# Attention heads of a mixer: transposes, copies, exponentials and maxima in another order

## The edit

On TensorE the two first transposes of a head come ahead of the first unit instead of behind it (except in head 3, which is as before). On ScalarE three exponentials come first, then two copies, then the last exponential and the last two copies; before, exponentials and copies alternated. On VectorE the first unit comes behind the third maximum instead of the second, and the second unit ahead of the inversion of the sums; in head 3 it comes ahead of the fourth maximum also.

```diff
@@ -830,9 +830,9 @@
                         scores(h + 1, 0)
                         scores(h + 1, 1)
                         scores(h + 1, 2)
-                    first_unit()
                     turn(h, 0)
                     turn(h, 1)
+                    first_unit()
                 if h < 7:
                     scores(h + 1, 3)
                 mix(h, 0)
@@ -1363,18 +1363,16 @@
                         turned(h, 1)
                         for t in range(3):
                             exponential(h + 1, t)
-                        turned(h, 2)
-                        exponential(h + 1, 3)
-                        turned(h, 3)
-                        return
-                    for t in range(2):
-                        exponential(h + 1, t)
-                        turned(h, t)
+                    else:
+                        for t in range(3):
+                            exponential(h + 1, t)
+                        turned(h, 0)
+                        turned(h, 1)
                     if between is not None:
                         between()
-                    for t in range(2, TT):
-                        exponential(h + 1, t)
-                        turned(h, t)
+                    exponential(h + 1, 3)
+                    turned(h, 2)
+                    turned(h, 3)
 
                 signal(0)
                 act.wait_ge(latent_ready, c.next(latent_ready))
@@ -1895,14 +1893,16 @@
                     if h == 3:
                         query_ropes()
                         first_unit()
-                    maximum(h + 1, 0)
-                    maximum(h + 1, 1)
+                    for t in range(3):
+                        maximum(h + 1, t)
                     if h != 3:
                         first_unit()
-                    maximum(h + 1, 2)
+                    if h == 3:
+                        second_unit()
                     maximum(h + 1, 3)
+                    if h != 3:
+                        second_unit()
                     invert_sums(h + 1)
-                    second_unit()
                     mixed(h)
 
                 def scale_tiles(srcs, at, by):
```

## The program it belongs to

```python
s = jnp.einsum('bqhd,bkhd->bhqk', qb, k)
p = jax.nn.softmax(s, axis=-1)
o = jnp.einsum('bhqk,bkhd->bqhd', p, v)
...
z = x1 * fft_long_conv(v, k[:, 0], bias_d[0])
return x2 * fft_long_conv(z, k[:, 1], bias_d[1])
```

## Where the time went without the edit

| | |
|---|---|
| measured, median of 3 | 3628.95 us (3622.47 to 3635.46) |
| profiled execution, own time | 3628.95 us |
| profiled execution, span | 3627.1 us |
| TensorE matmul busy | 3377.9 us, 93% |
| VectorE busy | 1784.0 us, 49% |
| ScalarE busy | 757.6 us, 21% |
| GpSimd busy | 1972.0 us, 54% |
| chain that ended last | PE 77%, DVE 15%, issue 4%, ACT 2% |

### Its profile

How to read it: one execution, slowest core, us unless ns; L and a number is a source line. 1 busy time by engine, 2 the same in 40 slices (tenths; PEclk the granted TensorE clock), 3 DMA queues, 4 the chain that set the end, 5 groups by cost and what they waited for, 6 DMA issues and landing times.

```text
span 3627.1 us, 45101 instructions
## 1 busy us (share of the span) xinstructions
PE 3377.9 (93%) x14544; PEld 2632.0 (73%) x14544; DVE 1784.0 (49%) x1990; ACT 757.6 (21%) x1269; POOL 1972.0 (54%) x1148
## 2 busy tenths in 40 slices
PE   6999998989999999998989999879988999999997
PEld 4888874468887788876447888667766777778886
DVE  6432167663312633237655331656668776853313
ACT  2110014422211111012442220111122222222201
POOL 4446654446665536657526666534444455666664
PEclk9999999999999999999999999989999999999999
DMA  4223330023333222331012333312222122233332
GB/s 137 70 76 93 94 109 12 12 62 95 98 93 116 92 60 87 93 110 53 12 29 87 96 95 94 103 51 69 69 62 63 59 70 70 87 91 96 98 93 75
DMA packets 77138, 284.07 MB, mean 78 GB/s; under 512 B 9350, under 2 KB 9734, under 8 KB 75848
## 3 DMA queue, kind: packets, MB, share of 16 engines
q1 hardware_dynamic: 74016, 268.84, 24.8%
q10 hardware_dynamic: 2984, 13.41, 1.1%
HBM read 280.12 MB, written 2.10 MB: 78 GB/s over the span
## 4 chain that ended last, share of the span: by engine, by line
PE 77%; DVE 15%; issue 4%; ACT 2%; DMA 1%; DVEq 0%; ACTq 0%; SPq 0%
PE bank L539 23%; PE bank L543 22%; PE bank L544 22%; PE bank L662 2%; DVE x_lo L1605 1%; PE bank L742 1%; PE bank L788 1%; PE bank L806 1%; PE bank L732 1%; DVE xbc L2070 1%; DVE short L1784 1%; DVE x L1625 1%; DVE scaled L1910 1%; DVE y L1835 1%; PE bank L1011 1%
## 5 line engine op out<-in xcount | busy, mean ns | idle before, releaser
L439 POOL TENSOR_SCALAR w_hi<-raw 128x1024 fp32r<-128x1024 f32 x504 | 553.8, 1099 | 1569.2 <-PE bank L539 1560.1
L442 POOL TENSOR_TENSOR w_lo<-raw,w_hi 128x1024 fp32r<-128x1024 f32 x504 | 1265.7, 2511 | 42.0
L539 PE MATMUL bank<-x_hi,w_hi 128*128 128x512 f32 x2896 | 1161.3, 401 | 84.0 <-DVE x_lo L1605 43.1
L543 PE MATMUL bank<-x_lo,w_hi 128*128 128x512 f32 x2896 | 1144.1, 395 | 0.0
L544 PE MATMUL bank<-x_hi,w_lo 128*128 128x512 f32 x2896 | 1143.9, 395 | 0.0
L539 PEld LDWEIGHTS bank<-x_hi,w_hi 128*128 128x128 f32 x2896 | 555.0, 192 | 229.0 <-issue 97.4
L543 PEld LDWEIGHTS bank<-x_lo,w_hi 128*128 128x128 f32 x2896 | 554.4, 191 | 118.9 <-issue 4.9
L544 PEld LDWEIGHTS bank<-x_hi,w_lo 128*128 128x128 f32 x2896 | 553.6, 191 | 118.7
L544 PE MATMUL bank<-hidden_hi,w_lo 128*128 (+1 forms) x880 | 347.6, 395 | 0.0
L539 PE MATMUL bank<-hidden_hi,w_hi 128*128 (+1 forms) x880 | 347.6, 395 | 0.0
L543 PE MATMUL bank<-hidden_lo,w_hi 128*128 (+1 forms) x880 | 347.6, 395 | 0.0
(11 more groups left out here) (323 smaller groups left out, 3456.7 us busy)
## 6 DMA issues: line engine op xcount, KB each, us to landing
raw<-in_w SPq DMA_DIRECT2D x504, 512.0 KB, 3.6
dft<-in_dft ACTq DMA_DIRECT2D x2, 2048.0 KB
x<-in_x SPq DMA_DIRECT2D x2, 1024.0 KB, 6.9
filt_cos<-in_dft ACTq DMA_DIRECT2D x2, 1024.0 KB
filt_sin<-in_dft ACTq DMA_DIRECT2D x2, 1024.0 KB
out<-x SPq DMA_DIRECT2D x4, 512.0 KB, 2.6
mask<-in_mask ACTq DMA_DIRECT2D x1, 1536.0 KB, 6.7
sel<-in_sel ACTq DMA_DIRECT2D x1, 768.0 KB, 4.4
```

The costliest lines, as they stand in the source:

```text
L439: nc.gpsimd.tensor_scalar(w_hi[:, s % 2, :], raw[:, s, :], 1.0, 0.0, ALU.mult, ALU.add).then_inc(w_rounded, 1)
L442: nc.gpsimd.tensor_tensor(w_lo[:, s % 2, :], raw[:, s, :], w_hi[:, s % 2, :].bitcast(F32), ALU.subtract).then_inc(w_split, 1)
L539: first = nc.tensor.matmul(out, hi_w, hi, start=start, stop=False)
L543: nc.tensor.matmul(out, hi_w, lo, start=False, stop=False)
```

## Expected

TensorE sets the pace in the mixer's attention, broken by waits for copied transposes; only waits move. Per layer 7.5 + 2.5 + 1.5 - 1.3 = 10.2, twice 20 us, less one for overlapping copies: 3648 us, range 3634 to 3661.

## Timing with the edit

New time over old: 1.0121, so slower.

The changed kernel took 3672.34 us in the median (3671.11 to 3678.79), against 3630.01 us for the kernel before in the same comparison: a ratio of 1.0121, 95% interval 1.0100 to 1.0144, so 42 us slower. The profiled execution took 3670.76 us, its span is 3668.9 us. No instruction was added: both profiles have 45101.

A forecast was written before the change was run, and what follows sets the result against it.

The forecast's parts named there:

- the largest term: Head 3 of the mixer's attention: the mix waits for product, maximum, exponential and copy, released some 7.5 us later per layer.
- Head 3: Spectrum product ahead of the last maximum on VectorE delays the mix some 7.5 us; slack in head 4 hides little.
- heads 4 to 6: Together about 0: the last maximum is nearer, the transposes now stand ahead of the convolution.
- Head 2: Like head 0, first copy behind the third exponential, but without slow taps: about +1.5 us per layer.
- Head 0: First copy follows the third exponential, so a mix starts later: some 2.5 us by the end of the head.
- Head 1: One maximum instead of two ahead of the last copy after the convolution's update: about 1.3 us of waits goes.
- Its case for a time no slower than before: Six heads save 1.3 us each (16 us, both layers), head 3's wait absorbs head 4's (7 us): 3624; same 0.17, faster 0.05.

## Looking back

### Why the prediction had the direction and the largest term right, and half the size

The prediction said 3648 us, with a range of 3634 to 3661; 3672 us were measured, a loss of 42 us instead of 18. It forecast about 10 us per layer in the attention of the mixer; measured were 21.3 and 19.0 us. It failed on a wait in head 6 that it put at zero, on the slower clock behind the waits, for which it had no term, and on head 2, which it made too small.

**The main cause.** VectorE's second unit of a head now stands ahead of softmax work that other engines wait for. That edit alone, made in the kernel before, cost 31 of the 42 us in the median, and in the profiles 26.0 of the 40.3 us that the attention stretches grew by. In head 3 the spectrum product, which can only begin when TensorE's frequencies are done, stands ahead of the last row maximum; maximum, exponential and copies follow in a row, and TensorE waits 7.45 us for its last two mixes. In head 6 the centring stands ahead of the inversion of the sums, and scaling, squares and sums wait. The second part of the loss is ScalarE's order, in head 2 above all. With head 3, head 6 and ScalarE's order put back, the kernel took 3635.0 us against 3632.6 before.

**Head 3: the wait right, the total by luck.** The prediction followed the chain product, maximum, exponential, copy, and gave 7.5 us; the mix waited 7.45 us. That the head became 7.3 us longer in the first layer is partly chance: the two mixes behind the wait took 1.7 us more at the lower clock, which the prediction left out, and an earlier wait, of a score for an exponential, was 2.0 us shorter (2.23 instead of 4.23). In the second layer the head became 8.8 us longer. With this order alone put back, the wait vanished and the two stretches of attention took 21 us less.

**Head 6: the step that failed.** The prediction put heads 4 to 6 at zero together, and named only the last maximum and the transposes there. The diff moves the second unit ahead of the inversion in every head but 3, and head 6 has one. The profile before showed what stands behind it: the scaling at 712.49, and the squares at 714.96, on which TensorE already waited 0.90 us. The wait became 4.13 us, and the part from head 6 to the output projection 5.1 and 4.8 us longer. With this one order put back it fell to 31.7 us in both layers, against 31.5 before.

**Head 2: right in kind, too small.** The prediction took 1.5 us for the first copy behind the third exponential. The wait was 2.59 us in the first layer, and transposes and the second mix behind it ran at the lower clock (the mix 1.97 us instead of 1.07): the head took 4.3 us more. In the second layer it waited 2.74 us, the work behind ran at full clock, and the head took 2.9 us more. With ScalarE's old order the wait was gone and the head took 16.5 us in both layers, against 16.3 before.

**Head 0: near in size, wrong in mechanism.** It was to lose 2.5 us through a mix waiting for a copy. It lost 4.6 and 1.6 us; the mix found its copies ready. The transposes, now ahead of the transform, waited 1.91 us for the scaled probabilities, and the transform took 5.63 us where it had taken 3.60 (in the second layer 1.50 us of waiting and a transform at full clock). The predicted wait (1.87 us) came only when TensorE's old order was restored. So TensorE's new order hides the wait that ScalarE's new order makes here, and puts one of its own in its place. That the sizes lie near the forecast is chance.

**Head 1: gain too large.** 1.3 us was forecast, 0.3 us came. The gain is there when ScalarE's order is put back: the head then took 13.5 us in both layers, 1.2 less than the 14.7 of before, though the transposes still stood ahead of the transform. In the changed kernel the third copy stands behind the fourth exponential, and a mix waited 1.24 us for it; with ScalarE's old order the head's one wait for a copy was 0.30 us. The prediction counted ScalarE's order as a cost in heads 0 and 2, and not in head 1.

**The clock: left out.** Every term of the sum was a wait; none held the slower matmuls behind it. The granted clock of the two stretches fell from 0.96 to 0.90 and 0.93, and TensorE was busy 12.4 us longer on the same matmuls: nearly a third of the 40 us. The profile before had the price in it: behind the 4.2 us wait in head 3, one score took 2.05 us instead of 1.02.

```profile
654.31 2.05 PE L788 MATMUL bank<-mla_k,mla_q 96*128 96x512 f32 x2 [4.23 <-ACT probs L1330]
```

The Trainium skill, on its page "TensorE: Matmul & The Clock Gate", section "HAM oscillation — how this bites in real kernels", describes a matmul loop in which each long wait for data lowers the clock, so that the work behind it starts cold. The trace agrees for the two long waits of the first layer: behind 7.45 us two mixes took 3.64 us instead of 1.93, and behind 4.13 us the sums took 3.65 instead of 1.96. Behind the shorter waits the clock fell in some places and not in others.

**Smaller slips in the prediction.** It put the attention of a layer at about 110 us; the stretch took 152.7 and 149.6 us, but no term rested on it. Its case for a time no slower than before gives 3621 us from its own terms (15 us more for head 3, less 7 and less 16), not 3624.

**What stays open.** Putting back head 6 alone or ScalarE's order alone shortened the stretches by 4.9 and 8.5 us, but the medians were 3673.2 and 3671.1 us, as in the changed kernel. In the profiled executions 7.3 and 9.7 us came back in parts that neither edit touches. Over all eight profiles those parts took 3324.8 us (before) to 3336.0 us. Their time goes with the granted clock. Between the same two matmuls, far ahead of any edit, TensorE was busy throughout and took 198.4 us at a clock of 1.00 in the changed kernel (98.98 to 297.35), 200.0 at 0.99 in the kernel before (100.19 to 300.15), and 204.8 at 0.97 with ScalarE's order put back (99.46 to 304.23). Why the clock differed there, no run isolated. So the split of the 42 us rests on the stretches, not on the medians of single edits; the whole and the main cause rest on medians as well.

### What to carry to other kernels

When a change moves a block of work in a shared helper, go through every call that hands it something, and ask for each: what can this block wait for, and what stands behind it now? A block that starts only when TensorE is done must not stand ahead of a small operation (a 0.7 us maximum, a 0.2 us inversion) whose inputs are ready and on which two other engines wait. And price a new wait of TensorE as the wait and the slower matmuls behind it, from a place in the profile where both can be read.

### What the runs showed of the hardware

The lower clock of TensorE (1.2 instead of 2.4 GHz) came after some waits well under 3 us, and not after others of the same length. In head 2 of the first layer of the changed kernel a wait of 2.59 us was followed by a mix of 1.97 us instead of 1.07. In head 2 of its second layer the same instructions waited 2.74 us, and the same mix took 1.07:

```profile
1778.40 1.04 PE L806 MATMUL bank<-square,scaled 128*64 128x512 f32 x2 [2.74 <-ACT square L1342]
...
1779.96 1.07 PE L806 MATMUL bank<-square,scaled 128*64 128x512 f32 x2
```

In head 0 of the first layer, a score waited 2.29 us in the kernel before and the transform behind it took 3.60 us; with TensorE's order put back in the changed kernel the score waited 2.27 us and the transform took 5.23. So the length of a wait alone does not tell what follows it.

The same code so took different time in the two layers of one execution. The timeline of the changed kernel at the start of the second layer's heads:

```profile
1730.58 2.05 PE L788 MATMUL bank<-mla_k,mla_q 96*128 96x512 f32 x2 [3.21 <-ACT probs L1330]
1732.42 5.62 PE L742 MATMUL bank<-dft,out_spectrum 128*128 128x512 f32 x8
1737.88 2.74 PE L788 MATMUL bank<-mla_k,mla_q 96*128 96x512 f32 x6
1742.11 1.06 PE L797 MATMUL bank<-ident,probs 128*128 128x128 f32 x8 [1.50 <-ACT probs L1337]
1743.01 3.60 PE L742 MATMUL bank<-dft,out_spectrum 128*128 128x512 f32 x8
```

Here the clock was low in the first inverse transform (5.62 us) and full in the second (3.60). In the first layer it was the other way round: the first took 3.60 us, waits of 2.28 and 1.91 us followed, and the second took 5.63. The slow transform of the second layer was partly free, since the exponentials ran meanwhile and the scores behind it had nothing to wait for. So this part took 23.5 us in one layer and 27.2 in the other.
